# A mixture-of-experts trunk on one core: the feature order moves from the layer norm's write to the gather's read

## Chip, cores and metric

One core of one Trainium2 chip. The metric is the device time of one launch in microseconds (us), median of three runs. Everything is fp32.

## The reference, cut to what matters

A trunk of two layers over 256 tokens of 2048 features. Each layer is a mixer (projection, windowed attention and a gated delta rule, output projection), a layer norm, a mixture of experts with 16 experts of which each token uses two, and a second layer norm.

```python
for l in range(DEPTH):                                   # DEPTH = 2
    mix = hybrid_mixer(x, w_in[l], ..., w_out[l], cos, sin)
    x = layer_norm(ALPHA * x + mix, ln1_g[l], ln1_b[l])
    ffn = grouped_moe(x, router_w, router_bias, w_gate[l], w_up[l], w_down[l])
    x = layer_norm(ALPHA * x + ffn, ln2_g[l], ln2_b[l])

def grouped_moe(h, router_w, router_bias, w_gate, w_up, w_down):
    ...                                                  # gates: two experts for each token, of one group
    a = jnp.einsum('td,edf->etf', t, w_gate)             # 16 x 2048 x 512
    u = jnp.einsum('td,edf->etf', t, w_up)
    hidden = jax.nn.silu(a) * u * gates.T[..., None]
    out = jnp.einsum('etf,efd->td', hidden, w_down)      # 16 x 512 x 2048
```

## The kernel before

**Where x lives.** `x_nat` [128, 2, 2048] holds the tokens on partitions, in two tiles t of 128 tokens. `x_t` holds features on partitions and is made by transposes (`turn_x`, L614): chunk c of `xT` is the transpose of columns 128c to 128c+127 of `x_nat`. `acc`, in `mix_acc`, is the sum of the experts' outputs and starts as ALPHA times x.

**The order of the features.** A matmul contracts over the partition, so partition q of chunk c must hold the same feature on both sides. The expert weights come in pieces of 1 MB, and each partition should get a single run of 8 KB from memory. So before, feature d is taken as d = 16 q + c: partition q of `w_gate` and `w_up` reads rows 16q+4j to 16q+4j+3 as piece j (`"(p j k) f"`), and the router weight is read by the same rule (`"(p k) e"`). To match it, the first layer norm of a layer writes its result permuted: L1615 writes the centred product to a second buffer, `ln_tmp` (the space of `region_a`), and L1627 reads that and writes column c*128+q of `x_nat`, two halves a tile. The layer's second norm (`rnd` = 1, L1622) writes in natural order. ScalarE undoes the permutation as it fills `acc` (L1268).

**The expert stage.** The experts go in pairs, 8 pairs or turns a layer in these runs, 64 slots for each expert. A turn on TensorE is: 16 gate and 16 up matmuls for each expert of the pair (L1033), transposes, a scatter of the turn before into token order (L1001 and L1003, added to `acc` by VectorE), the down products (L1070), and then the gather of the next turn's tokens (L989): `x_nat`, a 128x128 block for each chunk and tile, is the stationary operand, the 0/1 matrix `pick2` is the moving one, and the result goes to four PSUM banks, from which ScalarE copies it to `xg_half` (L1277). A gather is 32 fp32 matmuls, each of two LDWEIGHTS and two MATMUL instructions in the profile: 64 of each. The first gather of a layer stands ahead of the first turn, behind the router.

**What sets the order.** All weights come over one queue (SP), 24 pieces a turn: 8 gate, 8 up, 8 down. They rotate through 12 slots of 1 MB: six in `ring`, three in `region_b`, one in `conv_sq`, two in `x_t`. A slot is loaded again when TensorE says that it has read it (`ring_free`, and `down_done` for the last two). While the norm and router of a layer run, the 12 slots are filled ahead, the last two once the router has read `x_t` (`logit_done`).

**The start.** VectorE opens layer 0 only when x, the router bias and the router weight have landed (`once_loaded`, 4 x 16).

Of the kernel before, what the change touches and what calls it, by code (L numbers as in the profile page):

```python
# [25 lines left out]
ACT = mybir.ActivationFunctionType  # L26
ALU = mybir.AluOpType
AX = mybir.AxisListType

P = 128  # L30
# [52 lines left out]
def trunk(nc, x_in, positions, w_in, attn_sinks, conv_w, a_log, dt_bias, dn_norm_w, w_out, ln1_g, ln1_b,  # L83
          router_w, router_bias, w_gate, w_up, w_down, ln2_g, ln2_b, out):

    depth, D, proj_dim = w_in.shape
    T = x_in.shape[1]
    NT = T // P
    KC = D // P
# [7 lines left out]
    n_exp = router_w.shape[1]  # L97
# [6 lines left out]
    ALPHA = float((2 * depth) ** 0.25)  # L104
# [41 lines left out]
    with ctx:  # L146
        def sb(name, shape, dt=F32):
            return ctx.enter_context(nc.sbuf_tensor(name, shape, dt))
# [4 lines left out]

        ring = sb("ring", [P, RING, PIECE])
        x_nat = sb("x_nat", [P, NT, D])
        x_t = sb("x_t", [P, KC * T])
        xT = x_t[:, :].rearrange("p (c t) -> p c t", c=KC)
        mix_acc = sb("mix_acc", [P, KC * T])
        mixT = mix_acc[:, :].rearrange("p (c t) -> p c t", c=KC)
        acc = mix_acc[:, :].rearrange("p (t d) -> p t d", t=NT)  # L160

        region_a = sb("region_a", [P, 7168])
# [31 lines left out]
        ln_par = region_cd[:, 0:2 * D].rearrange("p (g d) -> p g d", g=2)  # L195

        slot_gate = sb("slot_gate", [P, 1])
        ln_tmp = region_a[:, 0:NT * D].rearrange("p (t d) -> p t d", t=NT)
        gate_col = sb("gate_col", [P, NT, 2])
        k_rot = sb("k_rot", [P, NT, n_kv, 2, HEAD_DIM])  # L200
        v_nat = sb("v_nat", [P, NT, n_kv * HEAD_DIM])
# [16 lines left out]
        pick2 = prob_flat[:, 1024:1024 + 2 * P].rearrange("p (t s) -> p t s", t=NT)  # L218
# [36 lines left out]
        w_rout = sb("w_rout", [P, KC, 32])  # L255
# [20 lines left out]
        mean_var = sb("mean_var", [P, NT, 2])  # L276
        ln_s = sb("ln_s", [P, 3, NT])
# [26 lines left out]
        once_loaded = signal("once_loaded", 0)  # L304
# [102 lines left out]

        w_in_v = w_in.rearrange("l (k p) n -> l p k n", p=P)
        w_out_v = w_out.rearrange("l (k p) n -> l p k n", p=P)
        w_gate_v = w_gate.rearrange("l e (p j k) f -> (l e) p j (k f)", p=P, k=4)  # L410
        w_up_v = w_up.rearrange("l e (p j k) f -> (l e) p j (k f)", p=P, k=4)
        w_down_v = w_down.rearrange("l e (f p) d -> (l e) p f d", p=P)

        def piece(n):
# [87 lines left out]
        def _(sp):  # L502
# [3 lines left out]
                sp.dma_start(x_nat[:, t, :], x_in[0, t * P:(t + 1) * P, :]).then_inc(once_loaded.sem, 16)  # L506
            sp.dma_start(b_rout[:, :], router_bias.partition_broadcast(P)).then_inc(once_loaded.sem, 16)
            sp.wait_ge(consts.sem, 1)
            sp.dma_start(w_rout[:, :, 0:n_exp], router_w.rearrange("(p k) e -> p k e", p=P)).then_inc(once_loaded.sem, 16)

# [86 lines left out]
            for t in range(NT):  # L599
                for side in range(2):  # L600
                    cols = slice(side * D // 2, (side + 1) * D // 2)
# [6 lines left out]
        def _(pe):  # L608
# [13 lines left out]
            with pe.Fori(0, depth) as l:  # L622
# [101 lines left out]
                for k in range(KC):  # L724
                    a = k % 4
                    m = pe.matmul(bank[4][32 * a:32 * a + 32, 0:T], w_ab[:, k, :], xT[:, k, :],
                                  start=(k < 4), stop=(k >= KC - 4))
# [3 lines left out]
                for g in range(4):  # L731
                    t, c = g // 2, 4 * (g % 2)
# [23 lines left out]
                for h in range(n_q):  # L756
# [5 lines left out]
                    b = bank[4 + h % 4]  # L762
# [25 lines left out]
                for h in range(n_q + 2):  # L788
                    if h < n_q:
                        if h >= 2:  # L790
                            pe.wait_ge(pt_read.sem, pt_read.at(l, h - 1))
                        for j in range(3):
                            m = pe.transpose(bank[4 + h % 2][:, j * P:(j + 1) * P],
                                             probs[:, h, j * P:(j + 1) * P], ident[:, :])
# [54 lines left out]
                for half in range(2):  # L849
# [4 lines left out]
                    for t in range(NT):  # L854
# [17 lines left out]
                        for h in range(HALF):  # L872
                            m = pe.matmul(bank[7][:, h * P:(h + 1) * P], k_h[:, h, tok], q_h[:, h, tok],
                                          start=True, stop=True)
# [9 lines left out]
                    for lev in range(LEVELS):  # L884
                        for t in range(NT):
# [3 lines left out]
                            for h in range(HALF):  # L889

                                m = pe.matmul(bank[4 + 2 * t][:, h * P:(h + 1) * P], l_t[:, t, h],  # L891
                                              inv[:, t, h] if lev else ident[:, :],
                                              start=True, stop=True)
                            m.then_inc(lt_done.sem, 1)
                        meanwhile(2 - half)
                        for t in range(NT if lev else 0):
# [5 lines left out]
                            for h in range(HALF):  # L902
                                m = pe.matmul(bank[4 + 2 * t][:, h * P:(h + 1) * P], masked[:, t, h],  # L903
                                              inv_t[:, t, h], start=True, stop=True)
# [8 lines left out]
                    for h in range(HALF):  # L913
                        m = pe.matmul(bank[7][:, h * P:(h + 1) * P], k_in[:, h], inv_t[:, 1, h], start=True, stop=True)
# [6 lines left out]
                    for h in range(HALF):  # L921
                        m = pe.matmul(bank[5][:, h * P:(h + 1) * P], a_t[:, 0, h], v_new[:, 0, h], start=True, stop=True)
# [60 lines left out]
                def gather():  # L983

                    for b in range(4):
                        for j in range(4):
                            for t in range(NT):
                                c = 4 * b + j
                                m = pe.matmul(bank[GATHER_BANKS[b]][:, j * P:(j + 1) * P],  # L989
                                              x_nat[:, t, c * P:(c + 1) * P], pick2[:, t, :],  # L990
                                              start=(t == 0), stop=(t == NT - 1))
                        m.then_inc(gather_done.sem, 1)

# [102 lines left out]
        def _(act):  # L1096
# [6 lines left out]
            with act.Fori(0, depth) as l:  # L1103
                act.wait_ge(layer_open.sem, layer_open.at(l, 4))
                s = Steps(act, act_steps, l)
# [20 lines left out]
                for g in range(4):  # L1126
                    t, c = g // 2, 4 * (g % 2)
# [137 lines left out]
                act.activation(y_hi[:, :], zero[:, 0:1].to_broadcast([P, D]), ACT.Copy)  # L1265
                act.activation(y_lo[:, :], zero[:, 0:1].to_broadcast([P, D]), ACT.Copy).then_inc(y_ready.sem, 4)
                for t in range(NT):
                    m = act.activation(acc[:, t, :].rearrange("p (q c) -> p q c", c=KC),  # L1268
                                       x_nat[:, t, :].rearrange("p (c q) -> p q c", c=KC), ACT.Copy, scale=ALPHA)
                m.then_inc(acc_ready.sem, 1)  # L1270

                pairs0 = act.value_load(pairs[0:1, bass.ds(l, 1)], min_val=0, max_val=depth * TURNS // 2)
# [42 lines left out]
        def _(dve):  # L1315
# [27 lines left out]
            with dve.Fori(0, depth) as l:  # L1343
# [263 lines left out]
                def layer_norm(rnd, t, src, loaded, signal_to):  # L1607

                    s.sync()
                    s.do(dve.memset(ln_s[:, :, t], 0.0))  # L1610
                    dve.bn_aggr(mean_var[:, t, :], stats[:, t, :, :]).then_inc(var_ready.sem, 1)
                    dve.wait_ge(var_ready.sem, var_ready.at(l, 2 * rnd + t + 1))
                    dve.wait_ge(loaded.sem, loaded.at(l, 32))
                    mid = x_nat if rnd else ln_tmp
                    s.do(stt(out=mid[:, t, :], in0=src[:, t, :], scalar=mean_var[:, t, 0:1], in1=ln_par[:, 0, :],  # L1615
                             op0=ALU.subtract, op1=ALU.mult))
                    dve.wait_ge(ln_sqrt.sem, ln_sqrt.at(l, 2 * rnd + t + 1))
                    s.link(dve.reciprocal(ln_s[:, 1, t:t + 1], ln_s[:, 0, t:t + 1]))
                    for side in range(2):
                        cols = slice(side * D // 2, (side + 1) * D // 2)  # L1620
                        if rnd:
                            stt(out=x_nat[:, t, cols], in0=x_nat[:, t, cols], scalar=ln_s[:, 1, t:t + 1],  # L1622
                                in1=ln_par[:, 1, cols], op0=ALU.mult, op1=ALU.add).then_inc(signal_to.sem, 1)
                        else:

                            half = slice(side * KC // 2, (side + 1) * KC // 2)
                            stt(out=x_nat[:, t, cols].rearrange("p (c q) -> p q c", q=P),  # L1627
                                in0=ln_tmp[:, t, :].rearrange("p (q c) -> p q c", c=KC)[:, :, half],
                                scalar=ln_s[:, 1, t:t + 1],
                                in1=ln_par[:, 1, :].rearrange("p (q c) -> p q c", c=KC)[:, :, half],  # L1630
                                op0=ALU.mult, op1=ALU.add).then_inc(signal_to.sem, 1)

                for i in range(N_OUT - 1):
                    for t in range(NT):
# [177 lines left out]
```

## Time and profile before

| | us |
|---|---|
| median of three runs | 2209.69 (2209.01 to 2210.1) |
| profiled execution, its own time | 2209.69 |
| its span, first to last instruction | 2207.9 |
| TensorE matmul busy | 2046.0 (93%) |
| TensorE weight load busy (overlaps it) | 1213.9 (55%) |
| VectorE busy | 706.3 (32%) |
| ScalarE busy | 329.5 (15%) |
| DMA traffic | 539.00 MB, mean 244 GB/s |

The profiled execution took the median's time, so sums over its rows stand directly against the median; 1.8 us lie outside its span. Matmuls are pipelined and their ends are modelled, so the time from one start to the next is the safer measure of what one costs.

### The profile page before, as it was taken

The numbers are of one execution on the slowest core, as the hardware profiler recorded it, in microseconds if no ns is written. First come the engines' busy times: TensorE is split into PE (matmuls) and PEld (weight loads), VectorE is DVE, ScalarE is ACT, GpSimd is POOL, SyncE is SP. The second block draws the span as 40 slices with busy tenths as digits, with TensorE's granted clock in tenths as the row PEclk, the third lists the DMA queues.
The fourth block names the chain that finished last, engine by engine and source line by source line (L and its number), as shares of the span: only waits on it lengthen the run. The fifth ranks groups of instructions, "written<-read, shape, count | busy, mean of one in ns | idle before, by whom it ended". The sixth has DMA issues, their size and how long they took to land.

```text
span 2207.9 us, 25900 instructions
## 1 busy us (share of the span) xinstructions
PE 2046.0 (93%) x9818; PEld 1213.9 (55%) x9819; DVE 706.3 (32%) x1241; ACT 329.5 (15%) x600; POOL 15.8 (1%) x102
## 2 busy tenths in 40 slices
PE   7999999999899999999699999999998999999995
PEld 4678866675444444444347788676754444443442
DVE  2125445552431101111411345455525211110115
ACT  0103220101121111111101032201013111111111
POOL 2000000000000000000000000000000000000000
PEclk9999999999899999999899999999999999999998
DMA  6434242104579999999734343421045799999995
GB/s 219 153 115 134 96 138 92 58 20 169 214 301 422 422 422 422 422 422 422 301 113 157 101 134 111 137 77 58 20 180 220 328 422 422 422 422 422 422 422 217
DMA packets 128745, 539.00 MB, mean 244 GB/s; under 512 B 15824, under 2 KB 20368, under 8 KB 78224
## 3 DMA queue, kind: packets, MB, share of 16 engines
q1 hardware_dynamic: 128656, 537.83, 62.3%
q8 instruction: 54, 0.88, 0.2%
q14 instruction: 35, 0.29, 0.0%
HBM read 535.70 MB, written 2.10 MB: 244 GB/s over the span
## 4 chain that ended last, share of the span: by engine, by line
PE 58%; DMA 33%; DVE 5%; issue 3%; ACT 1%; SPq 1%; POOL 0%; DVEq 0%; ACTq 0%; POOLq 0%
PE bank L681 16%; DMA x_t<-in_w_up_dram 16%; DMA x_t<-in_w_down_dram 16%; PE bank L670 16%; PE bank L1033 5%; PE bank L1070 4%; PE bank L705 2%; PE bank L891 2%; PE bank L903 2%; PE bank L900 2%; PE bank L614 1%; DVE v_rot L1462 1%; PE bank L989 1%; PE bank L764 1%; PE bank L763 1%
## 5 line engine op out<-in xcount | busy, mean ns | idle before, releaser
L670 PE MATMUL bank<-x_t,ring 128*128 128x256 f32 x1536 | 351.6, 385 | 0.0
L670 PEld LDWEIGHTS bank<-x_t,ring 128*128 128x128 f32 x1536 | 289.4, 192 | 54.8 <-issue 18.2
L681 PE MATMUL bank<-ring,x_t 128*128 128x512 f32 (+1 forms) x640 | 256.8, 555 | 5.8 <-DVE x_t L1349 5.8
L1033 PE MATMUL bank<-ring,prob_t 128*64 128x512 f32 x768 | 174.0, 595 | 36.8 <-DMA ring<-in_w_up_dram 36.8
L1765 DVE TENSOR_TENSOR region_a<-bank,region_a 128x512 f32<-128x512 f32 x16 | 11.1, 692 | 587.0 <-PE bank L1033 587.0
L681 PEld LDWEIGHTS bank<-ring,x_t 128*128 128x128 f32 x640 | 120.7, 192 | 120.4 <-issue 117.1
L681 PE MATMUL bank<-ring,mix_acc 128*128 128x512 f32 x384 | 174.9, 593 | 1.5 <-ACT mix_acc L1235 1.5
L1033 PEld LDWEIGHTS bank<-ring,prob_t 128*64 128x64 f32 x768 | 58.4, 137 | 149.4 <-issue 149.4
L989 PEld LDWEIGHTS bank<-prob_t,x_nat 128*128 128x128 f32 x1024 | 119.7, 198 | 14.4 <-issue 11.4
L989 PE MATMUL bank<-prob_t,x_nat 128*128 128x128 f32 x1024 | 122.8, 283 | 2.8 <-DVE prob_t L1699 2.8
L1033 PE MATMUL bank<-ring,region_a 128*64 128x512 f32 x512 | 113.4, 595 | 0.0
L1070 PE MATMUL bank<-region_b,region_a 128*64 128x512 f32 x384 | 112.7, 592 | 0.0
L1774 DVE SCALAR_TENSOR_TENSOR y_lo<-bank,slot_gate,y_hi 128x512 fp32r<-128x512 f32 x64 | 48.0, 750 | 188.2 <-ACT y_hi L1300 183.0
L681 PEld LDWEIGHTS bank<-ring,mix_acc 128*128 128x128 f32 x384 | 68.5, 191 | 65.0 <-issue 63.0
L1760 DVE TENSOR_TENSOR mix_acc<-bank,mix_acc 128x512 f32<-128x512 f32 x144 | 88.1, 681 | 9.9 <-PE bank L1003 9.6
L1001 PE MATMUL bank<-y_hi,scat_rows 128*128 128x512 f32 x144 | 61.9, 430 | 19.5 <-DVE mix_acc L1760 16.4
L1070 PEld LDWEIGHTS bank<-region_b,region_a 128*64 128x64 f32 x384 | 35.9, 137 | 73.2 <-issue 73.2
L1033 PE MATMUL bank<-x_t,region_a 128*64 128x512 f32 x256 | 58.4, 596 | 17.1 <-DMA x_t<-in_w_up_dram 17.1
L1300 ACT ACTIVATE y_hi<-bank,slot_gate 128x512 fp32r<-128x512 f32 x64 | 44.0, 687 | 189.8 <-PE bank L1070 189.8
L1033 PEld LDWEIGHTS bank<-ring,region_a 128*64 128x64 f32 x512 | 35.4, 137 | 65.8 <-issue 63.9
L1070 PE MATMUL bank<-x_t,region_a 128*64 128x512 f32 x256 | 58.4, 596 | 9.0 <-DMA x_t<-in_w_down_dram 9.0
L1450 DVE SCALAR_TENSOR_TENSOR conv_sq<-bank,taps,conv_sq 128x255 f32<-128x255 f32 (+1 forms) x144 | 62.7, 477 | 2.5
(343 smaller groups left out, 2209.7 us busy)
## 6 DMA issues: line engine op xcount, KB each, us to landing
ring<-in_w_gate_dram SPq DMA_DIRECT2D x96, 1024.0 KB, 23.1
ring<-in_w_in_dram SPq DMA_DIRECT2D x80, 1024.0 KB, 5.0
ring<-in_w_up_dram SPq DMA_DIRECT2D x64, 1024.0 KB, 19.1
region_b<-in_w_down_dram SPq DMA_DIRECT2D x48, 1024.0 KB, 22.8
ring<-in_w_out_dram SPq DMA_DIRECT2D x32, 1024.0 KB, 5.3
region_b<-in_w_gate_dram SPq DMA_DIRECT2D x32, 1024.0 KB, 21.1
x_t<-in_w_up_dram SPq DMA_DIRECT2D x32, 1024.0 KB, 23.5
ring<-in_w_down_dram SPq DMA_DIRECT2D x32, 1024.0 KB, 20.7
```

Of the source, the lines that this page charges most:

```text
L670: m = pe.matmul(b[c // 2][:, (c % 2) * T:(c % 2 + 1) * T], w[:, kk, c * P:(c + 1) * P], xT[:, k, :], start=(k == 0 and c % 2 == 0), stop=( ...
L681: m = pe.matmul(b[t][:, 0:width], lhs[:, k, t * P:(t + 1) * P], w[:, kk, 0:width], start=(k == 0), stop=(k == KC - 1))
L705: m = pe.matmul(bank[2 * (i % 2) + t][:, :], mixT[:, k, t * P:(t + 1) * P], piece(n)[:, kk, :], start=(k == 0), stop=(k == KC - 1))
L891: m = pe.matmul(bank[4 + 2 * t][:, h * P:(h + 1) * P], l_t[:, t, h], inv[:, t, h] if lev else ident[:, :], start=True, stop=True)
L900: pe.matmul(bank[5 + 2 * t][:, h * P:(h + 1) * P], inv_t[:, t, h], masked[:, t, h], start=True, stop=True)
L989: m = pe.matmul(bank[GATHER_BANKS[b]][:, j * P:(j + 1) * P], x_nat[:, t, c * P:(c + 1) * P], pick2[:, t, :], start=(t == 0), stop=(t == NT ...
L1001: pe.matmul(bank[SCATTER_BANKS[n]][:, :], scat[:, t, :], y_hi[:, c * PANEL:(c + 1) * PANEL], start=True, stop=False)
L1033: m = pe.matmul(bank[2 + w][rows, :], xg_half[k // 8][:, k % 8 * P + rows.start:k % 8 * P + rows.stop], exp_slot[(n + e) % EXP_SLOTS][:, k ...
L1070: m = pe.matmul(bank[4 + c][rows, :], hid_t[:, f, rows], exp_slot[(n + e) % EXP_SLOTS][:, c * PANEL:(c + 1) * PANEL], start=(f == 0), stop ...
L1450: s.do(stt(out=o[:, back:T], in0=src[:, 0:T - back], scalar=w_c, in1=o[:, back:T], op0=ALU.mult, op1=ALU.add))
L1760: tt(a, bank[SCATTER_BANKS[n]][:, :], a, ALU.add).then_inc(scat_added.sem, 1)
L1774: stt(out=y_lo[:, cols], in0=bank[4 + c][:, :], scalar=slot_gate[:, 0:1], in1=y_hi[:, cols], op0=ALU.mult, op1=ALU.subtract).then_inc(y_re ...
```

## The change

The expert and router weights are now read with feature d = 512 j + 4 q + k (`"(j p k) f"`): piece j is one block of 1 MB in memory, and a partition still gets a run of 8 KB of it. The router weight is read in natural order (`"(k p) e"`), 16 runs of 64 bytes for each partition. The first layer norm writes in place and in natural order, by the code that the second one already had; `ln_tmp` is gone, and ScalarE fills `acc` straight. The gather takes its stationary operand through a view, `x_rows`, in which the 128 columns of a block lie four elements (16 bytes) apart.

```diff
+        x_rows = x_nat[:, :, :].rearrange("p t (j q k) -> p t j k q", q=P, k=4)
...
-        w_gate_v = w_gate.rearrange("l e (p j k) f -> (l e) p j (k f)", p=P, k=4)
-        w_up_v = w_up.rearrange("l e (p j k) f -> (l e) p j (k f)", p=P, k=4)
+        w_gate_v = w_gate.rearrange("l e (j p k) f -> (l e) p j (k f)", p=P, k=4)
+        w_up_v = w_up.rearrange("l e (j p k) f -> (l e) p j (k f)", p=P, k=4)
...
-            sp.dma_start(w_rout[:, :, 0:n_exp], router_w.rearrange("(p k) e -> p k e", p=P)).then_inc(once_loaded.sem, 16)
+            sp.dma_start(w_rout[:, :, 0:n_exp], router_w.rearrange("(k p) e -> p k e", p=P)).then_inc(once_loaded.sem, 16)
...
                             for t in range(NT):
-                                c = 4 * b + j
                                 m = pe.matmul(bank[GATHER_BANKS[b]][:, j * P:(j + 1) * P],
-                                              x_nat[:, t, c * P:(c + 1) * P], pick2[:, t, :],
+                                              x_rows[:, t, b, j, :], pick2[:, t, :],
                                               start=(t == 0), stop=(t == NT - 1))
...
                 for t in range(NT):
-                    m = act.activation(acc[:, t, :].rearrange("p (q c) -> p q c", c=KC),
-                                       x_nat[:, t, :].rearrange("p (c q) -> p q c", c=KC), ACT.Copy, scale=ALPHA)
+                    m = act.activation(acc[:, t, :], x_nat[:, t, :], ACT.Copy, scale=ALPHA)
...
-                    mid = x_nat if rnd else ln_tmp
-                    s.do(stt(out=mid[:, t, :], in0=src[:, t, :], scalar=mean_var[:, t, 0:1], in1=ln_par[:, 0, :],
+                    s.do(stt(out=x_nat[:, t, :], in0=src[:, t, :], scalar=mean_var[:, t, 0:1], in1=ln_par[:, 0, :],
                              op0=ALU.subtract, op1=ALU.mult))
...
-                        if rnd:
-                            stt(out=x_nat[:, t, cols], in0=x_nat[:, t, cols], scalar=ln_s[:, 1, t:t + 1],
-                                in1=ln_par[:, 1, cols], op0=ALU.mult, op1=ALU.add).then_inc(signal_to.sem, 1)
-                        else:
-
-                            half = slice(side * KC // 2, (side + 1) * KC // 2)
-                            stt(out=x_nat[:, t, cols].rearrange("p (c q) -> p q c", q=P),
-                                in0=ln_tmp[:, t, :].rearrange("p (q c) -> p q c", c=KC)[:, :, half],
-                                scalar=ln_s[:, 1, t:t + 1],
-                                in1=ln_par[:, 1, :].rearrange("p (q c) -> p q c", c=KC)[:, :, half],
-                                op0=ALU.mult, op1=ALU.add).then_inc(signal_to.sem, 1)
+                        stt(out=x_nat[:, t, cols], in0=x_nat[:, t, cols], scalar=ln_s[:, 1, t:t + 1],
+                            in1=ln_par[:, 1, cols], op0=ALU.mult, op1=ALU.add).then_inc(signal_to.sem, 1)
```

## Rows read from the trace of the kernel before

**Rows 1.** The page's slices: 40 equal stretches, busy tenths, granted clock, DMA.
```profile
PE   7999999999899999999699999999998999999995
PEclk9999999999899999999899999999999999999998
GB/s 219 153 115 134 96 138 92 58 20 169 214 301 422 422 422 422 422 422 422 301 113 157 101 134 111 137 77 58 20 180 220 328 422 422 422 422 422 422 422 217
```

**Rows 2.** Windows: us, busy and (count) of PE, PEld, DVE, ACT, POOL, clock, DMA, GB/s.
```profile
611.00:615.00 4.00, 3.65 (x18) 3.65 (x19) 3.50 (x25) 3.24 (x1) 0.00 (x0) 0.53 0.00 0
615.00:621.00 6.00, 6.00 (x53) 5.51 (x53) 5.40 (x16) 2.39 (x4) 0.00 (x0) 1.00 0.00 0
630.00:640.00 10.00, 10.00 (x48) 3.31 (x46) 0.00 (x0) 0.60 (x1) 0.00 (x0) 1.00 1.01 426
781.89:841.56 59.67, 55.12 (x282) 25.27 (x283) 8.97 (x15) 8.33 (x14) 0.00 (x0) 1.00 1.01 422
788.00:792.00 4.00, 4.00 (x38) 4.00 (x38) 0.00 (x0) 1.35 (x3) 0.00 (x0) 1.00 1.01 422
836.00:840.00 4.00, 4.00 (x22) 1.35 (x20) 0.00 (x0) 0.00 (x0) 0.00 (x0) 1.00 1.01 422
```

**Rows 3.** The chain that ended last, one turn: start, us, what.
```profile
786.02 25.58 DMA x_t<-in_w_up_dram
811.73 3.67 PE bank L1033 x16
816.14 25.29 DMA x_t<-in_w_down_dram
841.56 3.67 PE bank L1070 x16
```

**Rows 4.** Groups by line: TensorE's waits for DMA; busy, mean ns, idle.
```profile
L1033 PE MATMUL bank<-ring,prob_t 128*64 128x512 f32 x768 | 174.0, 595 | 36.8 <-DMA ring<-in_w_up_dram 36.8
L1033 PE MATMUL bank<-x_t,region_a 128*64 128x512 f32 x256 | 58.4, 596 | 17.1 <-DMA x_t<-in_w_up_dram 17.1
L1070 PE MATMUL bank<-x_t,region_a 128*64 128x512 f32 x256 | 58.4, 596 | 9.0 <-DMA x_t<-in_w_down_dram 9.0
```

**Rows 5.** TensorE's timeline over one turn: start, us, instructions, idle before.
```profile
785.48 7.41 PE L989 MATMUL bank<-prob_t,x_nat 128*128 128x128 f32 x64
792.82 7.09 PE L1033 MATMUL bank<-ring,region_a 128*64 128x512 f32 x32
...
811.73 3.65 PE L1033 MATMUL bank<-x_t,region_a 128*64 128x512 f32 x16 [1.33 <-DMA x_t<-in_w_up_dram]
816.70 3.65 PE L1033 MATMUL bank<-ring,prob_t 128*64 128x512 f32 x16 [1.31 <-DMA ring<-in_w_up_dram]
821.68 3.65 PE L1033 MATMUL bank<-ring,prob_t 128*64 128x512 f32 x16 [1.33 <-DMA ring<-in_w_up_dram]
...
841.56 3.65 PE L1070 MATMUL bank<-x_t,region_a 128*64 128x512 f32 x16 [0.59 <-DMA x_t<-in_w_down_dram]
```

**Rows 6.** ScalarE's timeline, the first gather's banks being read in layer 0.
```profile
615.04 0.60 ACT L1277 ACTIVATE region_a<-bank 128x512 f32<-128x512 f32 x1 [0.80 <-PE bank L989]
616.83 0.60 ACT L1277 ACTIVATE region_a<-bank 128x512 f32<-128x512 f32 x1 [1.19 <-PE bank L989]
```

**Rows 7.** Groups by line, one shape each: strided and straight ones, weight loads.
```profile
L1268 ACT ACTIVATE mix_acc<-x_nat 128x2048 f32<-128x2048 f32 x4 | 14.6, 3698 | 0.0
L1265 ACT ACTIVATE y_hi<-zero 128x2048 fp32r<-128x2048 f32 x2 | 3.8, 1898 | 0.0
L1627 DVE SCALAR_TENSOR_TENSOR x_nat<-region_a,ln_s,region_cd 128x1024 f32<-128x1024 f32 x8 | 15.3, 1996 | 0.1
L1622 DVE SCALAR_TENSOR_TENSOR x_nat<-x_nat,ln_s,region_cd 128x1024 f32<-128x1024 f32 x8 | 9.9, 1281 | 0.1
L989 PEld LDWEIGHTS bank<-prob_t,x_nat 128*128 128x128 f32 x64 | 7.2, 192 | 0.8 <-issue 0.8
L1033 PEld LDWEIGHTS bank<-ring,prob_t 128*64 128x64 f32 x48 | 3.7, 136 | 9.7 <-issue 9.7
```

**Rows 8.** The chain from the norm to the first gather, layer 0.
```profile
593.24 2.02 DVE x_nat L1627
...
595.31 3.89 PE bank L614 x16
...
611.35 9.01 PE bank L989 x64
```

**Rows 9.** The chain's first piece, at the start of the kernel.
```profile
3.15 7.65 DMA w_rout<-in_router_w_dram
```

More of the change, by code:

```diff
@@ L197, in trunk @@
         slot_gate = sb("slot_gate", [P, 1])
-        ln_tmp = region_a[:, 0:NT * D].rearrange("p (t d) -> p t d", t=NT)
         gate_col = sb("gate_col", [P, NT, 2])
```

## The prediction

> **What bounds the kernel now.** I read the slices of the page first. Two stretches of about 450 us have TensorE at 9 tenths and the DMA at 422 GB/s in every slice [rows 1]: these are the expert stages of the two layers. The windows then show one turn of such a stage, 59.67 us long: the DMA is busy all the time, and TensorE 55.12 us [rows 2]. The chain says the same in another way: it goes from a transfer into `x_t` to the matmuls that read it, and back to the next transfer [rows 3]. A turn brings 24 pieces of 1 MB (25.17 MB), which at 422 GB/s is 59.6 us. So the expert stage is bound by DMA, and TensorE waits. The reader is to see how little it waits: in one turn the idle times are 1.33, 1.31, 1.33 and 0.59 us [rows 5], 4.56 us together. Over both layers they are 36.8 + 17.1 + 9.0 = 62.9 us [rows 4], 31.5 a layer. A matmul of 512 columns is drawn 0.59 us long but the next starts after 0.43 us (a group of 16, in two row halves of 8, spans 3.65 us), so each of the four waits is really some 0.16 us longer: 5.2 us a turn, and 36.5 us for the seven turns of a layer that have waits. That is the cover for anything that makes TensorE slower there. The gather is on TensorE, one in each turn: 785.48 to 792.82, 7.34 us [rows 5].
>
> Ahead of the first turn there is no cover. The norm, the router and the first gather follow one another in the chain [rows 8], all slots are full, and the DMA moves 0 GB/s while the first gather runs [rows 2]. From 630 us on the DMA is at its full rate [rows 2], so whatever moves the first gather's end moves the whole stage.
>
> **The change, part by part.**
>
> *Layer norm.* The permuted write of half a tile takes 1996 ns, the same work in natural order 1281 ns [rows 7]; 0.72 us less each. Tile 0's halves lie under the last output panel. Of tile 1's two, the first is on the chain (593.24 to 595.31, then the transposes) [rows 8]; the second ends while TensorE and ScalarE are still busy with the first half's blocks. I take one, 0.7 us a layer; both would be 1.4. The first pass (L1615) keeps its form and is now in place, and costs the same.
>
> *Filling `acc`.* ScalarE's two reads at a stride of 512 bytes take 3.70 us each, a straight write of the same size 1.90 us [rows 7]. ScalarE becomes free 3.6 us earlier, but it then waited 0.80 us for the first gather bank anyway [rows 6]. Gain 0. Cover: the first bank of the gather; nothing is lost if the bank comes later.
>
> *Weights from memory.* Gate and up pieces keep 128 runs of 8 KB; only their spacing changes, to that which the down pieces have now (one block of 1 MB). A window in which mostly gate pieces move (788 to 792) and one in which down pieces do (836 to 840) both show 422 GB/s [rows 2]. Cost 0. The router weight is read once, and its landing opens layer 0: 7.65 us [rows 9]. Its runs on the chip's side were 64 bytes already; in memory they were 1 KB and are now 64 bytes. I take 0 and keep 1 us less and 3 us more as bounds, since nothing here times it apart.
>
> *The gather's stationary operand.* This decides. The 128 columns of a block are now read 16 bytes apart. A gather has 64 LDWEIGHTS, each followed by a MATMUL; 7.34 us / 64 = 0.115 us a pair. Is the load or the multiply the limit? A load of 128 columns is drawn 192 ns long and one of 64 columns 136 ns [rows 7], so 64 columns are 56 ns, and 128 are 112 ns. The multiply of 512 columns starts every 0.43 us, so 128 are 107 ns. Both are as long as the pair's pitch: they overlap, and a load that becomes longer lengthens each pair by as much. No stationary or moving operand of this kernel is strided now, so the price must come from other engines. From below: 0, if the read of one element in four costs the same. ScalarE's read at 512 bytes costs 3698 / 1898 = 1.95 times the straight one, VectorE's write at 512 bytes 1.56 times [rows 7]. From above: four times, if a read takes in all 16 bytes and pays for them. I take 1.95, because it is the only strided read of SBUF in the trace, knowing that its stride is 32 times as long.
>
> With it a gather takes 7.34 x 1.95 = 14.3 us, 7.0 more. For each layer:
> - seven gathers inside turns: 7 x 7.0 = 49, of which 36.5 lie in the waits; 12.5 remain. TensorE takes the DMA's place as the bound.
> - the first gather: it takes 9.01 us [rows 8] because its first 16 pairs run at half the clock (0.53 granted, 1.2 of 2.4 GHz) [rows 2]: 611.35 to 615.04 for them, then 1.79 us for the next 16 [rows 6]. The 48 fast pairs cost 48 x 0.109 = 5.2 more. The slow ones, now 0.23 each, cost between 0 (if the strided read has a time of its own) and 3.5. I take 0.8, so 6.0.
> - the norm: -0.7.
>
> Sum 17.8 a layer, 35.6 for two. 2209.7 + 35.6 = 2245. The sum stands against the profiled execution, which is the median. From the two nearest bounds: at 1.8 times, 7 x 5.9 - 36.5 = 5 and 4.5 for the first gather give +17 in all; at 2.15 times, 7 x 8.4 - 36.5 = 22.3 and 7.5 give +58.
>
> The Trainium skill, "SBUF — State Buffer", section "Door 1: The DMA port swizzle", speaks against this change: SBUF has lines of 16 bytes, at least two hits on a line are needed to hide the latency, and an access to a new line each time pays. Here every column is a new line, with one hit. The 1.95 of ScalarE agrees with it. The same passage ends by calling a stride of 4 fp32 values free; by that sentence the sum would be that of the first rival, 2208, and by the other that above, 2245.
>
> **The rivals.**
>
 Then only the norm's 0.7 us a layer is left: 2209.7 - 1.4 = 2208.3, no change that can be measured. Against it: both other engines pay for strides, whatever the direction.
>
> *It costs part of a load, and the waits swallow it.* At VectorE's 1.56 a gather grows by 4.1 us, 7 x 4.1 = 29 < 36.5, so the seven are free, and the first gather costs 48 x 0.063 + 0.5 = 3.5: 2 x (3.5 - 0.7) = +5.6, 2215. The point between this and the forecast is a gather 5.2 us longer, a ratio of 1.71.
>
> *All 16 bytes are paid.* Ratio 4: a gather grows by 22 us; 7 x 22 - 36.5 = 117.5, the first one 20, less 0.7: 2 x 137 = +274, 2484. Against it: ScalarE and VectorE, which also use 4 bytes of what lies at a place, pay less than double.
>
> *Faster: contiguous 1 MB pieces arrive faster.* Gate and up are 128 of a layer's 192 pieces. If they came 2% faster than 422 GB/s, the bound stage would lose 0.02 x 116 x 2.48 = 5.8 us a layer (12 pieces lie ahead), and TensorE's 36.5 us of waits have room for it: 2209.7 - 11.5 - 1.4 = 2197. It decides from 0.6% on, and only where the strided load is about free. Against it: the down pieces already have this form and come at the same 422 GB/s [rows 2].
>
> **How the numbers follow.** A measurement of this kernel tells about 0.2% (4.4 us) from no change. Chances: the forecast (about double) 0.42, free 0.33, partly hidden 0.09, fourfold 0.08, faster pieces 0.08. Faster is the last, 0.08. Within 0.2% are the free case and a part of the hidden one, 0.35. The rest is slower, 0.57. The forecast's own range is 2227 to 2268. The range for 8 in 10 has to take in the free case with the router's 1 us (2207) and most of the forecast's own: 2207 to 2266; it leaves out fourfold, faster pieces and the tip of the forecast's.
>
> **What would show it.** In the profile after: LDWEIGHTS of L989 near 300 ns in place of 192, and a gather of about 14.3 us in a turn. The waits of L1033 and L1070 for DMA gone or nearly, the slices below 422 GB/s (24 pieces in 61 us are 412), and the chain in the expert stage on TensorE. L1268 near 1.9 us and the norm's second pass at 1.28 us in both norms. The first gather near 15 us with 0 GB/s beside it. I am wrong if the pair's pitch stays at 0.115 us; then turns stay at 59.67 us and only the norm's gain is seen. I am wrong in size if the strided load is neither 1 nor 2 times the straight one, since beyond 1.71 each 0.1 of ratio costs 2 x 8 x 0.73 = 12 us.

## The result, and the profile after

| | before | after |
|---|---|---|
| median, us | 2209.7 | 2245.88 (2245.44 to 2246.16) |
| ratio | 1 | 1.0164, 95% interval 1.0146 to 1.0181 |
| span of the profiled execution | 2207.9 | 2244.7 |
| TensorE matmul busy | 2046.0 | 2147.0 |
| TensorE weight load busy | 1213.9 | 1323.2 |

The change made the kernel 36.2 us slower; 35.6 was forecast. The page of the kernel after, its slices, is to be set against [rows 1]:

```profile
PE   7999999899899999999799999998998999999996
PEclk9999999999899999999999999999998999999998
GB/s 222 144 113 132 108 137 75 57 20 187 206 338 422 422 412 406 405 406 405 264 119 151 113 132 111 128 64 55 20 206 187 386 422 422 412 405 406 406 405 175
```

The expert stages no longer hold 422 GB/s: from the third full slice on it is 405 to 412. That alone does not say whether the DMA became slower or was asked for less. The chain does (start, us, what; one turn, layer 0). Where [rows 3] alternates between transfers and matmuls, it now has TensorE alone:

```profile
793.65 15.13 PE bank L988 x64
808.78 27.62 PE bank L1032 x128
840.88 0.47 PE bank L1000
841.58 13.88 PE bank L1069 x64
855.46 15.13 PE bank L988 x64
```

A turn is 61.81 us, and the window of it has TensorE busy without a gap (columns as in [rows 2]):

```profile
793.58:855.39 61.81, 61.81 (x284) 32.48 (x282) 8.97 (x16) 8.34 (x14) 0.00 (x0) 1.00 1.00 412
```

The waits for DMA of [rows 4] and [rows 5] are gone: L1032 (L1033 before) shows none. The timeline of TensorE over the same turn, against [rows 5], and the gather's groups, against [rows 7] (line, engine, shapes, count, busy us, mean ns, idle before):

```profile
793.58 15.20 PE L988 MATMUL bank<-prob_t,x_nat 128*128 128x128 f32 x64
808.71 7.09 PE L1032 MATMUL bank<-ring,region_a 128*64 128x512 f32 x32
```
```profile
L988 PEld LDWEIGHTS bank<-prob_t,x_nat 128*128 128x128 f32 x1024 | 240.1, 329 | 14.4 <-issue 11.4
L1032 PE MATMUL bank<-ring,prob_t 128*64 128x512 f32 x768 | 170.2, 592 | 0.0
```

A gather in a turn goes from 7.34 to 15.13 us, the weight load from 192 to 329 ns. The source line in the profile is L988, the loop's; it is the gather. The norm and the router of layer 0, against [rows 8], and ScalarE's reads of the first gather, against [rows 6]:

```profile
592.40 1.29 DVE x_nat L1618
593.74 3.34 PE bank L614 x16
...
608.15 15.20 PE bank L988 x64
```
```profile
603.75 3.70 ACT L1267 ACTIVATE mix_acc<-x_nat 128x2048 f32<-128x2048 f32 x2
612.29 0.60 ACT L1275 ACTIVATE region_a<-bank 128x512 f32<-128x512 f32 x1 [4.84 <-PE bank L988]
615.92 0.60 ACT L1275 ACTIVATE region_a<-bank 128x512 f32<-128x512 f32 x1 [3.04 <-PE bank L988]
```

ScalarE fills `acc` in half the time and then waits 4.84 us where it had waited 0.80.

Where the 36.8 us between the two spans lie, by starts on the chains of both traces: from the first gather's start to the end of the last down product 473.5 and 473.4 us before, 494.6 and 494.6 after, +21.1 and +21.2. From the last output panel's start to the first gather 49.83 and 48.36 before, 47.47 and 47.75 after, -2.4 and -0.6. The start of the kernel (up to the last panel of layer 0) -0.8, the second layer's mixer with what lies ahead of it -1.6, the end 0.0. The start and the second mixer vary by as much between the kernels below, also where nothing of them was changed: the last panel of layer 0 starts anywhere between 559.6 and 561.9 us, and the stretch of the second mixer takes 572.4 to 575.2 us.

### The profile page after: what moved, and what is told of

Its sections match the earlier page's. It is cut to its first block, busy times and chain, and to the rows that moved or that the text cites. A ratio compares the mean times of both kernels' runs of the same rounds, so it can differ in the third digit from the quotient of the medians.

```text
span 2244.7 us, 25804 instructions
## 1 busy us (share of the span) xinstructions
PE 2147.0 (96%) x9818; PEld 1323.2 (59%) x9819; DVE 700.9 (31%) x1241; ACT 322.4 (14%) x600; POOL 15.9 (1%) x102
## 4 chain that ended last, share of the span: by engine, by line
PE 91%; DVE 5%; issue 2%; ACT 1%; DMA 0%; POOL 0%; DVEq 0%; ACTq 0%; POOLq 0%
PE bank L1032 20%; PE bank L681 16%; PE bank L670 15%; PE bank L988 11%; PE bank L1069 10%; PE bank L705 2%; PE bank L891 2%; PE bank L903 2%; PE bank L900 2%; PE bank L1000 2%; PE bank L1002 1%; PE bank L614 1%; DVE v_rot L1460 1%; PE bank L764 1%; PE bank L763 1%
## 5 line engine op out<-in xcount | busy, mean ns | idle before, releaser
L988 PEld LDWEIGHTS bank<-prob_t,x_nat 128*128 128x128 f32 x1024 | 240.1, 329 | 14.4 <-issue 11.4
L988 PE MATMUL bank<-prob_t,x_nat 128*128 128x128 f32 x1024 | 243.2, 400 | 2.8 <-DVE prob_t L1687 2.8
L1032 PE MATMUL bank<-ring,prob_t 128*64 128x512 f32 x768 | 170.2, 592 | 0.0
L1032 PEld LDWEIGHTS bank<-ring,prob_t 128*64 128x64 f32 x768 | 55.2, 137 | 109.6 <-issue 109.6
L1032 PE MATMUL bank<-ring,region_a 128*64 128x512 f32 x512 | 113.4, 595 | 0.0
L1032 PEld LDWEIGHTS bank<-ring,region_a 128*64 128x64 f32 x512 | 35.3, 137 | 65.9 <-issue 64.0
L1069 PE MATMUL bank<-ring,region_a 128*64 128x512 f32 x256 | 58.5, 598 | 0.0
L1460 DVE RECIPROCAL v_rot<-v_rot 128x512 f32<-128x512 f32 x16 | 53.6, 3347 | 13.6 <-ACT v_rot L1162 12.9
```

Source lines behind the costliest of these rows:

```text
L988: m = pe.matmul(bank[GATHER_BANKS[b]][:, j * P:(j + 1) * P], x_rows[:, t, b, j, :], pick2[:, t, :], start=(t == 0), stop=(t == NT - 1))
L1032: m = pe.matmul(bank[2 + w][rows, :], xg_half[k // 8][:, k % 8 * P + rows.start:k % 8 * P + rows.stop], exp_slot[(n + e) % EXP_SLOTS][:, k ...
L1069: m = pe.matmul(bank[4 + c][rows, :], hid_t[:, f, rows], exp_slot[(n + e) % EXP_SLOTS][:, c * PANEL:(c + 1) * PANEL], start=(f == 0), stop ...
L1460: s.link(dve.reciprocal(ra[:, :], ra[:, :]))
```

## The experiments

Each ran beside the kernel before on the same chip; ratios and differences are to the kernel before as it ran there (2208.4 to 2209.0 us). Cuts show the line that decides.

**E1. The strided load taken out of the changed kernel.**
```diff
-                                              x_rows[:, t, b, j, :], pick2[:, t, :],
+                                              x_nat[:, t, (4 * b + j) * P:(4 * b + j + 1) * P], pick2[:, t, :],
```

> The changed kernel, with the gather's stationary block read straight (128 neighbouring columns) in place of 16 bytes apart. It leaves the expert matmuls with features in the wrong order, so its output is not the reference's; the work is the same. Theory (the strided load is the whole cost): a pair's pitch goes back from 0.236 to 0.115 us, a turn to 59.67 us, DMA slices to 422 GB/s, and what is left of the change is the norm's gain: 2204 to 2208.5 us. Rival (the 1 MB blocks of gate and up arrive slower, 405 to 412 GB/s as the slices of the changed kernel show): the slices stay there and the time stays above 2235 us.

Measured: 2205.63 us, ratio 0.9987 (0.9978 to 0.9996). Its slices and its gather in a turn:
```profile
GB/s 229 144 115 134 96 137 93 58 20 172 219 308 422 422 422 422 422 422 422 297 120 156 102 128 115 134 77 58 20 190 212 339 422 422 422 422 422 422 421 217
```
```profile
663.12 7.41 PE L988 MATMUL bank<-prob_t,x_nat 128*128 128x128 f32 x64
```
The weights still come as 1 MB blocks, and they come at 422 GB/s. So 405 to 412 GB/s in the kernel after was TensorE asking for less. The rest of the change, without the strided load, is a gain of about 3 us.

**E2. The strided load put alone into the kernel before.**
```diff
+        x_rows = x_nat[:, :, :].rearrange("p t (j q k) -> p t j k q", q=P, k=4)
...
-                                              x_nat[:, t, c * P:(c + 1) * P], pick2[:, t, :],
+                                              x_rows[:, t, b, j, :], pick2[:, t, :],
```

> The kernel before, with only the gather's stationary block read 16 bytes apart (wrong order of features in the experts, same work). Theory: each gather 15.1 us in a turn and 15.2 us ahead of the first; a layer gains 7 x 7.8 - 39.6 (the waits measured between the two traces) + 6.2 = 21.2 us, and nothing is given back by the norm: 2209.7 + 42.4 = 2252 us, so 4 to 7 us slower than the whole change. Rival (the parts need one another, or the memory pattern is the cause): near 2210 us.

Measured: 2248.5 us, ratio 1.0187 (1.0173 to 1.0201): +39.6 us, 3.4 more than the whole change's 36.2, where 4 to 7 more were expected. Gathers are 15.20 us long, as in the kernel after. The strided load costs what it costs by itself, and the rest of the change gives some 3 us back, as in E1.

**E3. Columns 8 bytes apart, runs of 4 KB.**
```diff
-        x_rows = x_nat[:, :, :].rearrange("p t (j q k) -> p t j k q", q=P, k=4)
+        x_rows = x_nat[:, :, :].rearrange("p t (j h q k) -> p t j h k q", h=2, q=P, k=2)
...
-        w_gate_v = w_gate.rearrange("l e (j p k) f -> (l e) p j (k f)", p=P, k=4)
+        w_gate_v = w_gate.rearrange("l e (j h p k) f -> (l e) p j h (k f)", p=P, h=2, k=2)
```
with `w_up_v` changed alike.

> The changed kernel with features as d = 512 j + 256 h + 2 q + k: the gather's columns lie 8 bytes apart, gate and up come in runs of 4 KB. If what costs is a new 16-byte line for every column (1.85 ns each), 128 columns now touch 64 lines, 118 ns, no more than the multiply: pitch 0.115 to 0.12 us, turns of 59.67 us, 2204 to 2209 us. Rival (any stride over 4 bytes costs a read of its own): pitch 0.236 us and about 2246 us. Second rival (runs of 4 KB arrive slower than 8 KB): pitch 0.115 but slices under 422 GB/s, 1% less being 9 us more.

Measured: 2222.89 us, ratio 1.0068 (1.0054 to 1.0081). A gather is
```profile
725.33 7.80 PE L991 MATMUL bank<-prob_t,x_nat 128*128 128x128 f32 x64
```
so the load is nearly free, and the second rival holds: the slices of the expert stage show 412 to 414 GB/s, a turn is 60.88 us (786.17 to 847.05). TensorE waits for DMA more than before. Within that turn the DMA moves 410 GB/s in each window of 4 us from 794 to 818, while gate and up pieces come, and 420 to 422 from 822 to 838, while the down pieces with their 8 KB runs come. The loss of 14 us is the shorter run's: 422 / 410 is 3% on gate and up, at the prediction's 3 us a layer for each per cent some 18 us over both layers, less the 3 us that the rest of the change gains (an estimate).

**E4. Natural order everywhere, runs of 2 KB.**
```diff
-        w_gate_v = w_gate.rearrange("l e (j p k) f -> (l e) p j (k f)", p=P, k=4)
+        w_gate_v = w_gate.rearrange("l e (j h p) f -> (l e) p j h f", p=P, h=4)
```
with `w_up_v` changed alike and the gather read straight, as in E1.

> The changed kernel in natural order everywhere (d = 512 j + 128 k + q): straight gather, natural norm, gate and up in runs of 2 KB. If the run's length does not matter at this rate: 2204 to 2208.5 us. Rival (shorter runs arrive slower): pitch 0.115 us, but the expert stage's slices fall below 422 GB/s; each per cent is 3 us a layer for gate and up alone, so 3% would be some 18 us: 2225 us.

Measured: 2257.17 us, ratio 1.0222 (1.0208 to 1.0236), the slowest of all. The rival holds, with three times the loss that it expected (+48 us where 16 were counted). Nearly all of one turn (63.2 us long, 790.31 to 853.52)
```profile
790.30:853.10 62.80, 54.93 (x284) 25.21 (x282) 8.66 (x15) 7.96 (x14) 0.00 (x0) 1.00 1.04 398
```
has the DMA busy all the time at 398 GB/s. That is a mean: the windows of 4 us from 798 to 826, with the 2 KB runs of gate and up, show 386 to 388 GB/s, those from 830 to 846, with the 8 KB runs of down, 420 to 424. So gate and up come 9% slower and not 3%. By the same estimate as in E3 that is 54 us less 3, near the 48 measured. This is what the odd feature order buys.

**E5. Half a dose of plain work in the gather of the kernel before.**
```diff
-                        for j in range(4):
+                        for j in [j for j in range(4) for _ in range(2 if b < 2 else 1)]:
```

> The kernel before, nothing strided, with the matmuls of the gather's first two banks issued twice (32 more pairs of load and multiply in each gather, same result). It doses the cover: 32 x 0.115 = 3.7 us more in each gather. Theory (a layer's seven gathers inside turns have 39.6 us of waits for DMA in front of them, the first one has none): 7 x 3.7 = 26 is swallowed, the first gathers show, 2 x 3.7 = +7.4 us, and turns stay at 59.67 us. Rival (work on TensorE adds to the time wherever it lies): 16 x 3.7 = +59 us.

Measured: 2215.58 us, ratio 1.0026 (1.0015 to 1.0038), +6.6 us. The turn stays 59.65 us (739.02 to 798.67 in the timeline). The waits have shrunk, against [rows 4]:
```profile
L1033 PE MATMUL bank<-ring,prob_t 128*64 128x512 f32 x768 | 173.3, 594 | 12.5 <-DMA ring<-in_w_up_dram 12.5
L1070 PE MATMUL bank<-x_t,region_a 128*64 128x512 f32 x256 | 58.4, 596 | 9.1 <-DMA x_t<-in_w_down_dram 9.1
```
The cover is real: 56 us of work were added (3.6 in each of 14 gathers, 3.4 and 3.0 in the first gathers of the two layers) and 6.6 are seen.

**E6. The full dose**, the same edit with `2 if b < 4`.

> The kernel before with the matmuls of all four banks of the gather issued twice (64 more pairs, 7.34 us in each gather, nothing strided, same result). Theory: 7 x 7.34 - 39.6 = 11.8 a layer over the cover, and 7.3 for the first gather, 2 x 19.1 = +38 us; the waits for DMA gone, slices under 422 GB/s, as in the changed kernel. Rival (strides also disturb the DMA or the other engines, so that the changed kernel's loss needs them): waits remain and the loss is clearly under 30 us.

Measured: 2242.09 us, ratio 1.0149 (1.0132 to 1.0166), +33 us where 38 was expected. Most of the miss is the dose: the added pairs took 7.15 us a gather (7.0 and 6.6 in the first gathers), 113.7 us in all where 117.4 were counted. The waits are gone, a turn is 61.17 us (748.94 to 810.11), and the slices are 409 to 415 GB/s from the fourth full one of each stage on. Nothing is strided here. So the loss needs no more than TensorE time beyond the cover.

**E7. Columns 64 bytes apart.**
```diff
-        x_rows = x_nat[:, :, :].rearrange("p t (j q k) -> p t j k q", q=P, k=4)
+        x_rows = x_nat[:, :, :].rearrange("p t (q c) -> p t c q", c=KC)
```
with gate and up read as in the kernel before.

> The changed kernel with the weights of the kernel before (d = 16 q + c): natural norm, and the gather's columns 64 bytes apart. If the price is one new line of 16 bytes for each column, the distance beyond 16 bytes does not matter: pitch 0.236 us and 2244 to 2250 us. Rival (the price grows with the distance, which is why ScalarE at 512 bytes paid as much per element although it is slower): pitch over 0.25 us and more than 2255 us.

Measured: 2229.63 us, ratio 1.0095 (1.0078 to 1.0112). Both missed: the gather is shorter than at 16 bytes, not as long and not longer:
```profile
729.96 14.24 PE L988 MATMUL bank<-prob_t,x_nat 128*128 128x128 f32 x64
```
The pitch is 0.221 us and not 0.236. That 1.0 us a gather (14.17 against 15.13 from start to start) makes 16 us of the time shows how steep the slope is beyond the cover. Why 64 bytes are a little cheaper than 16 stays open.

**E8. The weights' view alone**, in the kernel before.
```diff
-        w_gate_v = w_gate.rearrange("l e (p j k) f -> (l e) p j (k f)", p=P, k=4)
+        w_gate_v = w_gate.rearrange("l e (j p k) f -> (l e) p j (k f)", p=P, k=4)
```

> The kernel before with only the new view of gate and up (blocks of 1 MB; order of features wrong in the experts, same work; router weight as before). Theory: 422 GB/s, turns of 59.67 us, no change, 2207 to 2211 us. Rival (the spacing in memory matters): slices other than 422 GB/s, each per cent 3 us a layer.

With `w_up_v` changed alike. Measured: 2208.45 us, ratio 0.9998 (0.9988 to 1.0007). No change, 421 to 422 GB/s.

**E9. Columns 12 bytes apart**, in the changed kernel, one run.
```diff
-                                              x_rows[:, t, b, j, :], pick2[:, t, :],
+                                              x_nat[:, t, 384 * b + j:384 * b + j + 3 * P - 2:3], pick2[:, t, :],
```

> The changed kernel with the gather's columns 12 bytes apart (wrong columns, so the experts' input is not the reference's; same number of loads). 128 columns then touch 96 lines of 16 bytes. Theory (1.85 ns for each line touched): a load takes 96 x 1.85 = 178 ns and the pair's pitch is 0.178 us, a gather 11.4 us. Rival A (any column that is not within 8 bytes of the last pays in full): pitch 0.236 us, gather 15.1 us. Rival B (below 16 bytes nothing is paid): 0.115 us, 7.4 us.

Measured: 2212.07 us beside 2208.68 (one run each), and the gather
```profile
727.65 11.46 PE L988 MATMUL bank<-prob_t,x_nat 128*128 128x128 f32 x64
```
which is 11.40 us to the next start, 0.178 us a pair: the theory's, and neither rival's. The seven in turns are just inside the cover (the waits of this kernel are down to 6.3 and 8.9 us over both layers).

**E10. The moving operand 16 bytes apart**, in the kernel before, one run.
```diff
+        pick_rows = prob_flat[:, 1024:1024 + 4 * P].rearrange("p (q k) -> p k q", k=4)
...
-                                              x_nat[:, t, c * P:(c + 1) * P], pick2[:, t, :],
+                                              x_nat[:, t, c * P:(c + 1) * P], pick_rows[:, t, :],
```

> The kernel before with the moving operand of the gather, not the stationary one, read 16 bytes apart (from a neighbouring area, so the gathered values are not the reference's; same work). Theory (the price is that of the memory's lines, whoever reads): a multiply of 128 columns takes 128 x 1.85 = 237 ns, pitch 0.236 us, time like the strided stationary block's, 2245 to 2252 us. Rival (the moving operand has another path): pitch 0.115 us and 2209 us.

Measured: 2240.79 us beside 2208.68, below the 2245 to 2252 that were expected. The load is drawn 208 ns long (192 before), the multiply 405 ns (275 before), and the gather is
```profile
732.89 14.76 PE L990 MATMUL bank<-prob_t,x_nat 128*128 128x128 f32 x64
```
0.230 us a pair (14.69 us to the next start, over 64), a little less than expected. In this run the moving operand pays nearly what the stationary one pays: the price is the reading's, whichever operand reads.

**E11. The permuted copy moved to ScalarE.** It keeps the straight gather and the 8 KB runs of the kernel before, and takes the permutation off the chain: the norm works in natural order in `ln_tmp`, transposes and router read that (so the router weight is read in natural order too), and ScalarE makes the permuted copy, reading straight and writing at a stride of 512 bytes.
```diff
-                transposes(g, lambda j: x_nat[:, t, (c + j) * P:(c + j + 1) * P], dst).then_inc(xt_done.sem, 1)
+                src = ln_tmp if rnd else x_nat
+                transposes(g, lambda j: src[:, t, (c + j) * P:(c + j + 1) * P], dst).then_inc(xt_done.sem, 1)
...
+                def permute(t):
+
+                    act.wait_ge(ln_done.sem, ln_done.at(l, 2 * t + 2))
+                    act.activation(x_nat[:, t, :].rearrange("p (c q) -> p c q", c=KC),
+                                   ln_tmp[:, t, :].rearrange("p (q c) -> p c q", c=KC), ACT.Copy)\
+                        .then_inc(perm_done.sem, 1)
...
+                permute(1)
+                for t in range(NT):
+                    m = act.activation(acc[:, t, :], ln_tmp[:, t, :], ACT.Copy, scale=ALPHA)
```

> A version meant to beat both: weights and gather as before (straight stationary block), but the first norm writes in natural order into its second buffer, transposes and router read that, and ScalarE, idle there, makes the permuted copy for the gather: tile 0 under the last panel, tile 1 in 3.7 us from about 603 us, done by 607, ahead of the gather at 611. Filling acc straight (2 x 1.9 us) and the zeros follow. Theory: from the start of the last panel to the first gather 47.2 to 47.8 us in each layer, as in every run here with a natural norm, where the permuted one has 47.9 in one layer and 49.8 in the other; 2.8 us less in all, gathers 7.4 us and 422 GB/s kept: 2204.5 to 2207.5 us, ratio about 0.9987. Rival (ScalarE's copy and fill come too late and push the first gather or the first turn): same or slower, 2209 us and more.

Measured: 2205.43 us, ratio 0.9986 (0.9976 to 0.9995), so 3 us faster than the kernel before and 40 faster than the change. The gain is small but as large as was expected. ScalarE's timeline in layer 0:
```profile
581.01 3.68 ACT L1245 ACTIVATE x_nat<-region_a 128x2048 f32<-128x2048 f32 x1 [4.79 <-DVE region_a L1634]
...
599.34 3.65 ACT L1245 ACTIVATE x_nat<-region_a 128x2048 f32<-128x2048 f32 x1
602.88 3.70 ACT L1277 ACTIVATE mix_acc<-region_a 128x2048 f32<-128x2048 f32 x2
...
611.47 0.60 ACT L1290 ACTIVATE region_a<-bank 128x512 f32<-128x512 f32 x1 [0.84 <-PE bank L991]
```
The first copy lies under the last panel, the second ends at 603.0 us, ahead of the gather's start at 607.65. From the last panel's start to the first gather it takes 47.24 and 47.60 us.

## Why the prediction was right, and where its sizes were off

*The gather's load decides: right.* E2 has the loss with this edit alone, E1 loses it with this edit undone. It was priced at 1.95 times from ScalarE's read at 512 bytes; the gather measured 15.13 / 7.34 = 2.06 times. 7.8 us more in place of 7.0, which is 5.5 us a layer over seven gathers. That the load and the multiply are equally long, so that a longer one shows at once, was right too: a longer load (E2) and a longer multiply (E10) each lengthen the pair. At 8 bytes (E3) the pair grows only from 0.115 to 0.12 us.

*The cover: right, a little small.* 36.5 us a layer were counted. From the two traces: a layer's stage took 473.5 us before and 494.6 after; the first gather grew by 6.2 us (9.01 to 15.20), the seven by 54.5, so 60.7 were added and 21.1 seen, and 39.6 were swallowed. For layer 1 (first gather 9.98 to 15.20) it is 59.7 - 21.2 = 38.5. The turn says the same: 61.81 without waits less the gather's 7.79 is 54.02 us of work, so a turn of 59.67 held 5.65 us of waits and not 5.2. E5 and E6 show the same cover with unstrided work: +6.6 us for a half dose, +33 for a full one (80.6 us swallowed, 40.3 a layer).

*TensorE takes the DMA's place as the bound: right.* Turn 61.81 us, no waits, 412 GB/s in the window of a turn.

*The first gather: right* (6.0 forecast, 6.2 and 5.2 measured), and the slow pairs cost little, as taken. At half the clock (0.50 granted in the window 608 to 612) the first 16 pairs of the kernel after are drawn 4.10 us long with the last multiply's 0.60, 0.233 each; the last 16, at full clock, are read 3.74 us after those before them, 0.234 each. The strided read has a time of its own, the same at 1.2 and 2.4 GHz.

*The norm: right in sign, too small, because a part of the gain was not counted.* 0.7 us a layer was taken, 1.4 in all; the stretch from the last panel's start to the first gather fell by 3.0 us over both layers, 2.4 in layer 0 and 0.6 in layer 1. This stretch in all runs (one profile of each), us:

| norm's write | layer 0 | layer 1 | sum |
|---|---|---|---|
| permuted: before | 49.83 | 48.36 | 98.2 |
| permuted: E2, E5, E6, E10 | 49.81 to 49.84 | 47.89 to 47.91 | 97.7 |
| permuted: E8 | 47.89 | 49.81 | 97.7 |
| natural: after, E1, E3, E4, E7, E9, E11 | 47.22 to 47.69 | 47.21 to 47.75 | 94.7 to 95.4 |

With the permuted write, one of the two layers takes 49.8 us and the other 47.9 (48.4 in the kernel before). In the long layer TensorE falls to 1.2 GHz in the second tile's transposes and is still there in the router's product of that tile; in the short one it falls too, but is back at 2.4 GHz for this product. The windows of the kernel before, layer 0:
```profile
594.00:598.00 4.00, 2.84 (x20) 2.36 (x13) 3.77 (x3) 0.88 (x2) 0.00 (x0) 0.53 1.02 426
598.00:602.00 4.00, 3.22 (x39) 2.34 (x38) 0.70 (x2) 2.11 (x4) 0.00 (x0) 0.50 1.03 430
```
and of the kernel after:
```profile
594.00:598.00 4.00, 3.22 (x23) 2.98 (x26) 2.26 (x3) 1.99 (x3) 0.00 (x0) 0.68 1.01 424
598.00:602.00 4.00, 1.65 (x36) 1.25 (x29) 1.81 (x8) 3.22 (x7) 0.00 (x0) 1.00 1.03 428
```
TensorE stands mostly idle while the norm of tile 1 is made, in both. In layer 0 of the kernel after, the clock was back for the second tile's product, and this took 1.12 us in place of 1.94. But the shorter write is not needed for that. In layer 1 of the kernel before, with the permuted write, the product took 1.12 us too, and E8's layer 0, with the permuted write as well, shows
```profile
598.00:602.00 4.00, 1.48 (x32) 1.08 (x24) 1.98 (x8) 3.29 (x7) 0.00 (x0) 0.99 1.01 420
```
The second tile's product at 1.2 GHz (1.93 or 1.94 us long) is seen in six of the twelve layers with the permuted write and in none of the fourteen with the natural one (1.12 or 1.13 us). That the write has a part in it is likely; what decides between the two stays open, as no run varied it alone. Where the clock was not held, a layer takes 47.2 to 47.8 us with the natural write and 47.9 or 48.4 with the permuted one: that part of the gain is about the 0.7 us that was forecast, or less. The part that the forecast left out is the clock's, and it came in layer 0 alone.

*Weights from memory, `acc`, the router's weight: right at 0.* E8 is 0.9998. `acc` gave ScalarE 3.6 us that nobody waited for. The router's weight landed after 7.79 us in place of 7.65, inside the bounds kept for it.

*How the sum came out so close.* Forecast for each layer 12.5 + 6.0 - 0.7 = 17.8; measured 14.9 + 6.2 - 2.4 in layer 0 and 16.0 + 5.2 - 0.6 in layer 1, that is 18.7 and 20.6, less 2.5 us in the start and the second mixer, which vary by as much without the change. The gather was under-priced by 5.5 us a layer, and the cover by 2 to 3, the norm by 0.8 and the untouched places by 1.2 each took that back. The closeness is partly luck; the mechanism and the order of the terms are not.

*The rule that was weighed.* The Trainium skill, "SBUF — State Buffer", section "Door 1: The DMA port swizzle", wants two hits on a 16-byte line. The runs agree: two columns to a line (E3) are nearly free, one to a line (E2, E10) doubles the time. The same note also calls a stride of 4 fp32 values free. That does not hold here: 15.13 us against 7.34.

## What to carry to other kernels

An operand's layout is paid by each engine that reads it, and a reading that is repeated in a loop is dearer than one write: here a permuting write, dearer by 0.7 us for each half tile, was traded for 16 gathers of twice the length. Before costing extra work on an engine that waits, add up its waits and ask how often the work stands where there are none; up to the sum it is nearly free (E5: 56 us added, 6.6 seen), beyond it every microsecond counts. If a permutation is needed, give it to an engine that is idle and off the chain (E11: 3 us faster than the kernel before).

## What the runs showed of the hardware

The time of an fp32 gather pair (one load and one multiply of 128 columns) goes with the number of 16-byte stretches, here called lines, that the strided operand touches. The pitch is the time from the gather's first start to the start of what follows it in a turn, over 64:

| columns apart | lines for 128 columns | gather to next start, us | pitch, us | ns a line |
|---|---|---|---|---|
| 4 bytes (before) | 32 | 7.34 | 0.115 | (bound by the columns) |
| 8 bytes (E3) | 64 | 7.74 | 0.121 | 1.89 |
| 12 bytes (E9) | 96 | 11.40 | 0.178 | 1.86 |
| 16 bytes (after) | 128 | 15.13 | 0.236 | 1.85 |
| 64 bytes (E7) | 128 | 14.17 | 0.221 | 1.73 |
| 16 bytes, moving (E10) | 128 | 14.69 | 0.230 | 1.79 |

Lines alone do not give the whole price, as 64 bytes are cheaper than 16 with the same number of them.

ScalarE's copy with a read at 512 bytes took 3698 / 2048 = 1.81 ns an element [rows 7], and the one in E11, with a straight read and a write at 512 bytes, 3.65 to 3.68 us, 1.79 ns: nearly the same time on another engine, and in either direction.

The DMA's rate with all its engines busy fell with the run's length in memory: 422 GB/s at 8 KB whatever the spacing (E1, E8), 410 where runs of 4 KB moved (E3), 387 where runs of 2 KB moved (E4).
